# Moving a gate-row broadcast, a weight load and the correction of the value rows to other steps of a two-layer fp32 kernel

**Profile.** The page is one execution under the profiler, slowest core; times in us unless marked ns, Lnnn a source line. Parts: engine busy times, 40 slices in busy tenths (PEclk is TensorE's granted clock), DMA queues, the critical chain, the costliest instruction groups (busy, mean ns, idle before and its releaser), DMA issues.

```text
span 974.1 us, 13132 instructions
## 1 busy us (share of the span) xinstructions
PE 958.2 (98%) x4712; PEld 799.3 (82%) x4712; DVE 676.3 (69%) x1237; ACT 548.7 (56%) x1085; POOL 83.4 (9%) x173
## 2 busy tenths in 40 slices
PE   8999999999999999999999999999999999999998
PEld 7878998978888888777787887798888888888886
DVE  6487888878788767668678886756535853774773
ACT  6448787753223257479887564655735644734520
POOL 4000000011121112000010000110000001000000
PEclk9999999999999999999999999999999999999999
DMA  8205222139787644734444224355867577573201
GB/s 298 84 24 185 68 67 98 58 140 352 279 318 281 177 146 149 268 108 121 115 150 123 73 66 156 147 124 136 210 204 182 161 216 185 118 222 125 86 33 55
DMA packets 36674, 148.70 MB, mean 153 GB/s; under 512 B 9193, under 2 KB 9193, under 8 KB 24706
## 3 DMA queue, kind: packets, MB, share of 16 engines
q1 hardware_dynamic: 23970, 101.41, 30.5%
q0 software_dynamic: 9568, 42.48, 16.6%
q10 hardware_dynamic: 3072, 3.98, 1.2%
HBM read 138.32 MB, written 5.27 MB: 147 GB/s over the span
## 4 chain that ended last, share of the span: by engine, by line
PE 84%; DVE 7%; ACT 5%; issue 2%; DMA 1%; POOL 0%; ACTq 0%; DVEq 0%; POOLq 0%
PE psum L2109 25%; PE psum L2110 24%; PE psum L2111 24%; PE psum L2277 3%; PE psum L2256 2%; PE psum L2306 2%; PE psum L2309 1%; DVE wl L1264 1%; DMA raw<-in_wall 1%; ACT two L1009 1%; DVE hl L1304 1%; ACT wh L702 1%; PE psum L2540 1%; DVE xt L1300 1%; ACT p_sb L836 0%
## 5 line engine op out<-in xcount | busy, mean ns | idle before, releaser
L2109 PE MATMUL psum<-hh,wh 128*128 128x512 f32 (+1 forms) x720 | 273.9, 380 | 0.7 <-DVE hl L1304 0.6
L2111 PE MATMUL psum<-hh,wl 128*128 128x512 f32 (+1 forms) x720 | 267.4, 371 | 0.0
L2110 PE MATMUL psum<-hl,wh 128*128 128x512 f32 (+1 forms) x720 | 267.2, 371 | 0.0
L1264 DVE TENSOR_TENSOR wl<-raw,wh 128x512 fp32r<-128x512 f32 x328 | 214.1, 685 | 45.6 <-ACT wh L702 45.1
L702 ACT ACTIVATE wh<-raw 128x512 fp32r<-128x512 f32 x328 | 189.0, 621 | 80.7 <-PE psum L2111 63.7
L2109 PEld LDWEIGHTS psum<-hh,wh 128*128 128x128 f32 x720 | 135.3, 188 | 24.5 <-DVE hl L1304 1.8
L2111 PEld LDWEIGHTS psum<-hh,wl 128*128 128x128 f32 x720 | 135.2, 188 | 23.8
L2110 PEld LDWEIGHTS psum<-hl,wh 128*128 128x128 f32 x720 | 135.5, 188 | 20.9 <-issue 1.0
L2109 PE MATMUL psum<-wh,ah 128*128 128x512 f32 x224 | 88.5, 395 | 0.0
L2111 PE MATMUL psum<-wh,al 128*128 128x512 f32 x224 | 87.3, 390 | 0.0
L2110 PE MATMUL psum<-wl,ah 128*128 128x512 f32 x224 | 87.2, 389 | 0.0
(11 more groups left out here) (336 smaller groups left out, 1632.8 us busy)
## 6 DMA issues: line engine op xcount, KB each, us to landing
raw<-in_wall SPq DMA_DIRECT2D x78, 1024.0 KB, 5.3
raw<-in_wall POOLq DMA_DIRECT2D x15, 1024.0 KB, 7.9
wa<-in_wada POOLq DMA_DIRECT2D x24, 512.0 KB, 6.0
gt<-in_wada POOLq DMA_DIRECT2D x20, 512.0 KB, 6.8
xt<-in_xcols SPq DMA_DIRECT2D x8, 264.0 KB, 8.3
cb<-c_rows SPq DMA_DIRECT2D x8, 264.0 KB, 3.5
x<-in_x SPq DMA_DIRECT2D x4, 512.0 KB, 10.2
x_kept<-x SPq DMA_DIRECT2D x4, 512.0 KB, 2.9
```

What stands on the lines that cost most here:

```text
L1264: e.tensor_tensor(home(w)[1][:, cs], raw_of(w, c), home(w)[0][:, cs].bitcast(F32), ALU.subtract).then_inc(v["wl"], 1)
L2109: e.matmul(out_, lh, rh, start=start, stop=False, skip_group_check=True)
L2110: e.matmul(out_, lh, rl, start=False, stop=False, skip_group_check=True)
L2111: return e.matmul(out_, ll, rh, start=False, stop=stop, skip_group_check=True)
```

**Starting point.**

| What | Value |
|---|---|
| median time | 975.87 us |
| profiled execution: time, span | 975.91 us, 974.1 us |
| TensorE busy | 958.2 us (98% of the span) |
| VectorE, ScalarE, GpSimd busy | 676.3, 548.7, 83.4 us |
| granted TensorE clock | 1.00 |
| TensorE busy in 480 to 510 us | 30.00 us |
| chain that ended last | PE 84%, DVE 7%, ACT 5%, issue 2%, DMA 1% |

**Computes.**

```python
mod = c_act @ w_ada[l] + b_ada[l]
sh1, sc1, gt1, sh2, sc2, gt2 = [m[:, None, :] for m in jnp.split(mod, 6, axis=-1)]
h = rmsnorm_2(x, g_norm1[l]) * (1.0 + sc1) + sh1
proj = h @ w_in[l]
...
o_sb = stick_breaking_attention(hs(q_sb, N_SB_HEADS), hs(k_sb, N_SB_HEADS), hs(v_sb, N_SB_HEADS))
...
o_ca = chunked_relpos_attention(q_ca, k_ca, hs(v_ca, N_CA_HEADS), rel_bias[l])
mixed = jnp.concatenate([o_sb.reshape(B, S, D_SB), o_ca.reshape(B, S, D_CA)], axis=-1)
x = x + gt1 * (mixed @ w_o[l])
```

**Modification.** It moves the calls of `gate_rows()` and `gate(0)` on GpSimd's queue behind the memset of one row that follows the second bias table. On SyncE's queue the weight load of each m now stands ahead of the value copies of m = 4, the one-row write into the value buffer goes from m = 3 to m = 4, and a wait for the duplicated queries and keys (`kd`) ahead of the weight load is taken out for m = 1 to 4. The first two value blocks are corrected and split two to four steps earlier.

```diff
-        DV, DV_UPPER, DV_LOWER = (90, 92, 113, 122), (91, 93, 114, 123), (92, 94, 115, 124)
+        DV, DV_UPPER, DV_LOWER = (87, 88, 113, 122), (88, 89, 114, 123), (89, 90, 115, 124)
@@ SyncE
                     values_out(3)
                     values_before(2)
                     values_before(3)
-                if m == 3:
+                loads_to(W_CA + m + 1 + NR)
+                if m == 4:
                     for j in range(4):
                         e.wait_ge(d[f"x{4 + j}"], 32)
 
                     e.wait_ge(g["strip"], 1)
                     e.dma_start(v_mem[0:1, :], dv[0][0:1, :]).then_inc(d["vm0"], 16)
-                if m == 4:
                     values_out(0)
                     values_out(1)
                     values_before(0)
                     values_before(1)
-                if 1 <= m < 5:
-
-                    e.wait_ge(d[f"kd{(3 + m) % 2}"], 64 * ((3 + m) // 2) - 64)
-                loads_to(W_CA + m + 1 + NR)
                 if m >= 6:
                     twice(2 + m)
@@ GpSimd
             for m in range(40):
                 load_tile(m)
-            gate_rows()
             for i in range(4):
...
                 e.tensor_tensor(r, r, half[:, 0:2], ALU.pow).then_inc(g["rs1"], 1)
-            gate(0)
             for m in range(40, 48):
                 load_tile(m)
...
                     e.wait_ge(v["tile"], 48)
                     e.memset(dv[0][0:1, :], 0.0).then_inc(g["strip"], 1)
+                    gate_rows()
+                    gate(0)
```

**Forecast.** The prediction took TensorE to bound the kernel where the change acts, with at most 1.5 us of idle time to return. Nothing lost and 0 to 1 us gained gave 975.87 to 975.5 us, range 974.2 to 977.0 us.

**Effect.** New time over old: 1.0076, so slower.

| What | Before | After |
|---|---|---|
| median time | 975.72 us (975.51 to 975.91) | 983.52 us (980.73 to 984.44) |
| ratio, 95% interval | | 1.0076 (1.0055 to 1.0096) |
| profiled execution: time, span | 975.91 us, 974.1 us | 980.64 us, 978.8 us |
| TensorE busy | 958.2 us (98%) | 960.0 us (98%) |

The change made the kernel slower, by 7.8 us at the median of four executions each. The profiled execution after is the quickest of its kind, and its span is 4.7 us longer than the one before. Timed a second time, the same kernel took 979.13 us against 975.67 us, 3.5 us slower (the fifth experiment).

A forecast was written before the change was run, and what follows sets the result against it.

The forecast's parts named there:

- its read was issued at 483.77 and needs about 2.5 us ... It has about 2 us of room: Value correction, moved from 492.01 to about 488.5: its rows would still arrive about 2 us before VectorE needs them.
- the sum: Whole kernel: nothing lost, 0 to 1 us gained, from 975.87 to 975.5 us.
- the 488.5 us of the prediction: Value correction on VectorE: moving three steps up would bring it from 492.01 to about 488.5 us.
- The prediction's way to the other side: Load delays copies, VectorE stands about 2 us at steps 87 and 88, TensorE runs dry: 978.5 us; slower 0.14.
- it should just fit: Gate stores and read, after 417 to 444.19: about 27 us for 12.13 us of issue and some 10 us per landing.
- The weight load that moved forward: Weight load issued at 485.89 goes some 7 us earlier; three units ahead of its use, so worth nothing.
- The two stretches: TensorE at 380 to 400 and 470 to 480 us: idle 0.31 and 1.23 us, at most 1.5 us to return.

The follow-up runs named there:

- the fifth experiment: The changed kernel itself, timed once more beside the kernel before on the same chip: 979.13 us against 975.67 us, ratio 1.0038 (1.0025 to 1.0050).

**Why the prediction was wrong.**

**The outcome.** The change was forecast to make no difference, 975.5 us in a range of 974.2 to 977.0 us. It made the kernel 7.8 us slower when it was first timed (983.52 against 975.72 us) and 3.5 us slower the second time (979.13 against 975.67 us). The main cause is a pair: a 1 MB weight load set ahead of the copies by which the value rows go to DRAM and come back, and the steps at which VectorE subtracts these rows moved up by three and by four (from 90 and 92 to 87 and 88). Neither half made TensorE wait for the values without the other. With the earlier steps alone the kernel took 975.77 us beside 975.60 us; with the whole change except that this one load stays behind the copies, 976.93 us; with the whole change except the earlier steps, 977.19 us. Only with both does VectorE wait long enough to stop TensorE. Of the 3.5 us of the second timing, taking away either half thus leaves 1.3 or 1.6 us over the kernel before. The smaller part is the move of the gate vector: with the whole change except that move the kernel took 978.07 us, 2.5 us over.

**The step that failed: "its read was issued at 483.77 and needs about 2.5 us ... It has about 2 us of room".** The prediction put the read of the values where it had been in the trace before, and in the next sentence noted that a 1 MB load now stood ahead of the copies. It gave the load no price in the sum. The price was in the profile: such a load took 5.3 us from issue to landing, and the copies 2.2 us. With the load in front, the load itself took 9.0 us and the copies of the second value block 3.3 to 5.4 us; SyncE's queue, which sends a read when the copies of its block have landed, stood 3.9 us ahead of the first read instead of 1.0 us at most, and that read left at 489.20 instead of 483.77 us (1 us of this is the gap of the gate vector, below). VectorE met the corrections about 3.5 us before the rows were there. One thing stays open in this: the first read also waits for the one-row write into the value buffer, which the change moved behind the load too, and the trace does not tell whether it or the first block's copies landed last. The second read waits for copies alone and was late as well. The Trainium skill says (DMA: Bandwidth & Descriptors, "Issuing engines are not separate DMA queues") that transfers of all issuers run on the same 16 engines and interleave; the trace agrees, as the load and the copies behind it on SyncE's queue both took longer, and so did the copies of the keys on that queue under a read of GpSimd's queue (about 5 instead of 2.3 us).

The room itself was also misjudged. The 2.5 us are what the profile gives as the middle value of copies and reads together; the two reads alone took 3.4 and 4.4 us in the kernel before. And VectorE came to step 87 earlier than the 488.5 us of the prediction: with the earlier steps alone it was there at 487.22 us and waited 0.58 us. So there was no room for the load to use up; what kept the earlier steps harmless by themselves was slack on the way from VectorE to TensorE.

**What a wait of VectorE costs.** The prediction's way to the other side named this chain, with 2 us of wait at each of the two corrections and 978.5 us, near the 4.3 us of wait that the trace shows, but gave slower a chance of only 0.14. The traces give what was missing. VectorE's total wait at the two corrections and the gap of TensorE were 4.3 and 2.09 us, 2.6 and 0.37 us, 2.8 and 0.53 us in three executions that had both changes, and 1.25 and 0 us with the load behind the copies. The difference is 2.2 us in each of the first three: that much of the wait is swallowed, and between 2.6 and 4.3 us every further microsecond falls on TensorE in full. Where the 2.2 us lie is an estimate from the rows of the kernel before: VectorE idled 2.50 us there ahead of one instruction, 1.3 us of which the two corrections now fill, and its share of the transposed attention weights, which TensorE waits for, was ready at 492.10 us, 0.9 us before TensorE took it at 492.96; 2.1 us together. This is why the size spreads so much between executions: from the load's issue to the read's it took 8.2, 8.8 and 10.1 us, the read's own landing varies too, and only what lies over the slack counts.

**A term that the sum lacked: the clock.** After the 2.09 us gap the granted clock stood near 0.57, so close to the lower of its two levels (1.2 of 2.4 GHz), and the next eleven instructions took 3.56 instead of 1.96 us; then it was 1.00 again. Gaps of 1.06, 1.5 and 0.53 us left it at 1.00 in these traces. The Trainium skill tells (TensorE: Matmul & The Clock Gate, "HAM oscillation — how this bites in real kernels") of matmuls that follow a wait for a transfer and start again at half the rate; the trace agrees, with 0.63 us for a matmul that otherwise takes 0.39 us, but the waits of its example are about 3 to 5 us, and here one of 2.09 us was enough. In the profiled execution gap and clock together cost 3.7 of 4.7 us. The lower clock goes with the pair: over a whole execution the mean granted clock was 0.998 or less in all five executions of the first timing, in one of six of the second, and in three of ten with only the gate move undone (its slowest three, 979.3 to 979.9 us). It was never under 0.999 in forty executions of the kernels that had at most one half of the pair.

**The gate vector: "it should just fit".** The prediction compared the moved gate read with the mask of the next bias table, and that did fit: no wait for the mask shows. It did not look at the other transfers of that moment. In the changed kernel the 512 KB read left at 437.25 us, over the duplication of the keys, whose lower halves took about 5 us to land instead of 2.3 us, and TensorE waited 1.06 us for it (0.9 to 1.6 us in four executions). The prediction gave the wait taken off SyncE's queue no price at all. The gap needs the gate move and that queue's new order: with the gate move alone the kernel took 975.74 us beside 975.67 us and had no such gap, and with everything but the gate move it had none either. Which part of the new order is needed was not tried; that it is the dropped wait, which lets a weight load out 2.2 us earlier and so delays the gate write, is read from the order of the rows.

**What held.** The weight load that moved forward was worth nothing, as stated: TensorE waits no less for weights than before, 1.2 us in 2 waits. The two stretches said to hold at most 1.5 us to win, 380 to 400 and 470 to 480, kept their idle time, 0.31 us and 1.2 us. What was wrong was to bound the outcome by the idle time that could be won, on an engine that is 98% busy, and not by the waits that the new order could make.

**What stays open.** The three executions above 983 us have no trace. Their mean granted clock was 0.996 against 0.998 in the traced one at 980.64 us, so by estimate they lost 0.002 x 980 = 2 us more to the slower clock (1 to 3 us, as both figures are rounded), of the 2.9 us between that one and the median. Where the rest lies, and why the first timing of the kernel came out 4.4 us above the second, was not settled. So the pair is shown as the main cause of the 3.5 us of the second timing and of the traced execution; for the other 4.4 us of the first timing it is argued from the clock alone.

**To carry to other kernels.**

A transfer that starts early because its buffer is free can hold up whatever is issued behind it (here a queue stood 3.9 instead of 1.0 us for its copies): before a load is moved ahead, look for the chain on the same queue whose end an engine waits for (here store, read, subtract), and add the load to that chain. Moving the consumer earlier at the same time takes from the same slack. When TensorE is near 100% busy, a change of order can win only its idle time but can lose much more, since a gap can also bring the slower clock with it (here 1.60 us after a gap of 2.09 us).

**What was not expected.**

- An idle gap of 2.09 us was followed by over 3 us at a granted clock of 0.56 to 0.58, which cost 1.60 us more; gaps up to 1.6 us in the same kernels left the clock at 1.00.
- A wait of VectorE came through to TensorE with the same 2.2 us taken off in three executions, with gaps of 0.37, 0.53 and 2.09 us.
- A 2 KB store of the gate column, in pieces of one element, took 11.7 us to land in the kernel after. Two moves, a broadcast read of 512 KB and a load let out 2.2 us earlier, came with 0.9 to 1.6 us of wait at a third transfer when both were there, and with none when only one was.
